# Seven block products instead of eight for two of the three outputs of a convolution mixer's input projection, on half of the tokens

## The chip, the cores and the metric

The kernel runs on all 8 cores of one Trainium2 chip. Each core computes one of the eight sequences of the batch, with the same program and without talking to the others. The metric is the device time in microseconds of the slowest core; the kernel before takes 1376.19 us, the median of three runs (1375.19 to 1377.46).

## The reference, cut to what matters

A trunk of two layers. Layer 0 mixes tokens with gated linear attention, layer 1 with a short gated convolution; each is followed by a gated feed-forward network (FFN) with its own convolution of width 3. Sizes: 2048 tokens per core, width 1024, FFN width 2816. The change concerns the short convolution mixer of layer 1:

```python
def _rmsnorm(x, g):
    y = xf * lax.rsqrt(jnp.mean(xf * xf, axis=-1, keepdims=True) + RMS_EPS)
    return (y * g.astype(jnp.float32)).astype(x.dtype)

def _short_conv_mixer(x, w_in, conv_w, w_out):
    # y = W_out( B * conv_w3( C * (W_in x) ) )
    b_gate, c_gate, h = jnp.split(x @ w_in, 3, axis=-1)
    return (b_gate * _causal_dwconv(c_gate * h, conv_w)) @ w_out

# layer 1:
h = _rmsnorm(x, b_norm[j])
x = x + _short_conv_mixer(h, b_w_in[j], b_conv[j], b_w_out[j])
```

So for every channel and token three numbers come out of the input projection, called b, c and h here (h is named x in the changed code). The product z = c * h goes through a convolution over the token and its two predecessors (three taps), the result is multiplied by b, and the output projection follows.

## The kernel before

All activations stay on the core. `X` holds the residual (float32, 16 tiles of 128 tokens), `xn` the normed activations turned so that channels lie on partitions (bf16, 8 slices of 128 channels by 2048 tokens), `hh` the hidden activations, `wring` a ring of 16 weight slots that POOL's queue fills, `PS` the eight banks of PSUM (each 128 by 512 float32). The order of the work on every engine is written out by hand: each of PE, ACT and DVE runs one list of instructions strictly in order, and semaphores tie the lists together. An instruction that waits holds up everything behind it on its engine.

The stage of the convolution mixer comes in the middle of the program, after the third down projection of layer 0's FFN (L1081) and before the FFN of layer 1 (L1002). It works on *items*: one item is 128 output channels by 512 tokens, so there are 8 times 4, 32 in all, numbered m = 4 * channel slice + token quarter. For each item

- PE (`pe_conv`, L1154) makes b, c and h, in this order, each one bank of PSUM and 8 matmuls of 128x128 by 128x512;
- ACT (`act_conv`) copies c (L1481) and b (L1484) from PSUM, carries the last two tokens' z over from the item before (L1487, the *halo*), waits for z, and makes the third tap from it (L1489);
- DVE (`dve_conv`) multiplies the copied c by h straight from PSUM, which gives z (L1983), waits for ACT's tap, adds the two other taps (L1985, L1988), and multiplies by b (L1992), which gives one piece of `hh`.

PE takes the banks in turn. Before it writes one again it waits for the reader of what stood there eight outputs ago (semaphores `v_add`, `a_b`, `a_c`, `v_z`). The output projection (L1167) then makes 16 tiles of 128 tokens, two banks each; DVE adds them to `X` (L1528) and norms each tile for the next stage (L1632), ACT having made its sum of squares (L1217) and scale (L1225, L1227). The same engines do this at the start of the stage, for the tiles of the down projection before it: PE starts on the convolution mixer while DVE and ACT still add, norm and turn the last tiles.

In its FFN stages the kernel already uses Strassen's scheme in Winograd's form: a 2 by 2 block product made of seven products of half size instead of eight. There DVE makes the sums of weights (L1831, bf16, 1024 elements per partition) and of normed activations (L1845 to L1856, 2048 elements), ACT copies first results out of PSUM (L1444), and DVE adds later ones to them (L1947 to L1957).

POOL's queue loads the weights of the stage in four blocks of 256 output channels for each of b, c and h (L692), half of the ring at a time, and the output projection's rows after them (L696).

## Time and profile before

| | |
|---|---|
| median of three runs | 1376.19 us (1375.19 to 1377.46) |
| the profiled execution's own time | 1374.89 us |
| its span, slowest core (core 3) | 1373.4 us |
| spans of the eight cores | 1369.3 to 1373.4 us |
| granted clock, mean of each core | 0.995 to 0.997 |
| PE busy | 1344.8 us (98%), 6418 matmuls |
| DVE busy | 1030.0 us (75%) |
| ACT busy | 644.6 us (47%) |
| convolution mixer, input projection on PE | 715.77 to 881.53 us |
| its output projection on PE | 881.53 to 936.78 us |

The span is measured from the first to the last instruction of a core; the execution's own time has 1.5 us around it. Busy is the time in which an engine has an instruction in it. The granted clock is the share of the full TensorE clock that the chip let the engine have: 1.00 is the upper of its two levels (2.4 GHz), and a stretch partly at the lower one (1.2 GHz) shows a number between. A PE row of the timeline is a run of matmuls; the `379 ns` of one matmul in the page overlaps its neighbours, and what one costs in a row of them is the distance from start to start.

### The profile page before, as it was taken

The numbers are of one execution on the slowest core, as the hardware profiler recorded it, in microseconds if no ns is written. First come the engines' busy times: TensorE is split into PE (matmuls) and PEld (weight loads), VectorE is DVE, ScalarE is ACT, GpSimd is POOL, SyncE is SP. The second block draws the span as 40 slices with busy tenths as digits, with TensorE's granted clock in tenths as the row PEclk, the third lists the DMA queues.
The fourth block names the chain that finished last, engine by engine and source line by source line (L and its number), as shares of the span: only waits on it lengthen the run. The fifth ranks groups of instructions, "written<-read, shape, count | busy, mean of one in ns | idle before, by whom it ended". The sixth has DMA issues, their size and how long they took to land.

```text
span 1373.4 us, 20336 instructions; the slowest of 8 cores (1369.3 to 1373.4 us)
## 1 busy us (share of the span) xinstructions
PE 1344.8 (98%) x6418; PEld 604.9 (44%) x6418; DVE 1030.0 (75%) x1381; ACT 644.6 (47%) x1139; POOL 207.9 (15%) x319
## 2 busy tenths in 40 slices
PE   7999999999999999999999999999999999999997
PEld 3434444444444444444444444444444444444443
DVE  5766666667898788977795555676789888897778
ACT  5756775644530555035563333345452055503556
POOL 6222121201201121012000001000111012101200
PEclk9999999999999999999999999999999999999999
DMA  9986423925651764445555334256175166434525
GB/s 200 207 168 125 84 55 69 132 54 86 89 82 16 101 78 67 63 61 66 85 113 77 47 47 62 35 109 104 18 97 79 19 97 78 69 55 62 76 58 219
DMA packets 139641, 116.98 MB, mean 85 GB/s; under 512 B 85009, under 2 KB 118033, under 8 KB 139538
## 3 DMA queue, kind: packets, MB, share of 16 engines
q0 software_dynamic: 53552, 76.79, 37.9%
q1 hardware_dynamic: 85984, 38.90, 13.2%
q8 instruction: 54, 0.88, 0.3%
q14 instruction: 49, 0.40, 0.1%
q10 hardware_dynamic: 2, 0.00, 0.0%
HBM read 155.74 MB, written 8.39 MB: 120 GB/s over the span
## 4 chain that ended last, share of the span: by engine, by line
PE 75%; DVE 8%; DMA 5%; issue 5%; ACT 4%; SPq 2%; POOL 1%; DVEq 0%; ACTq 0%; POOLq 0%
PE PS L1002 18%; PE PS L1019 15%; PE PS L1133 13%; PE PS L1154 12%; PE PS L1081 5%; PE PS L856 4%; PE PS L1167 4%; PE PS L911 3%; DVE ffn_ga L1865 3%; DMA wring<-a_w_in 3%; DVE ffn_ga L1869 2%; SPq L449 1%; PE PS L773 1%; ACT ffn_ga L1429 1%; DMA gl_ot<-gl_of 1%
## 5 line engine op out<-in xcount | busy, mean ns | idle before, releaser
L1002 PE MATMUL PS<-xn,wring 128*128 128x512 bf16 x1664 | 362.7, 379 | 0.0
L1002 PEld LDWEIGHTS PS<-xn,wring 128*128 128x128 bf16 x1664 | 162.8, 98 | 196.3 <-issue 0.2
L1154 PE MATMUL PS<-xn,wring 128*128 128x512 bf16 x768 | 165.9, 379 | 0.0
L1429 ACT ACTIVATE ffn_ga<-ffn_ga 128x1024 f32<-128x1024 f32 x88 | 93.0, 1057 | 151.6 <-DVE ffn_ga L1869 151.5
L1444 ACT ACTIVATE ffn_ga<-PS 128x512 f32<-128x512 f32 x72 | 42.8, 595 | 226.0 <-PE PS L1019 226.0
L1584 DVE TENSOR_TENSOR X<-X,PS 128x512 f32<-128x512 f32 x224 | 139.5, 682 | 6.6 <-PE PS L1133 6.3
L1019 PE MATMUL PS<-xn,wring 128*128 128x512 bf16 x576 | 130.2, 379 | 0.0
L1154 PEld LDWEIGHTS PS<-xn,wring 128*128 128x128 bf16 x768 | 75.1, 98 | 90.6
L1133 PE MATMUL PS<-wring,hh 128*128 128x512 bf16 x512 | 113.1, 379 | 1.8 <-DVE hh L1909 1.8
L1528 DVE TENSOR_TENSOR X<-X,PS 128x512 f32<-128x512 f32 x128 | 84.2, 683 | 29.8 <-PE PS L911 16.8
L1909 DVE TENSOR_TENSOR hh<-ffn_ga,PS 128x1024 bf16<-128x1024 f32 x52 | 63.5, 1221 | 49.4 <-ACT ffn_ga L1429 49.2
L1217 ACT ACTIVATE xtm<-X 128x1024 bf16<-128x1024 f32 x68 | 71.9, 1057 | 58.8 <-DVE X L1528 49.6
L1019 PEld LDWEIGHTS PS<-xn,wring 128*128 128x128 bf16 x576 | 56.4, 98 | 68.0
L567 POOL DMA_DIRECT2D wring<-f_w_up x40 | 22.1, 560 | 414.7 <-PE PS L1002 183.8
L1081 PE MATMUL PS<-wring,hh 128*128 128x512 bf16 x384 | 83.2, 379 | 0.0
L1133 PEld LDWEIGHTS PS<-wring,hh 128*128 128x128 bf16 x512 | 49.8, 98 | 63.1 <-issue 3.7
L580 POOL DMA_DIRECT2D wring<-f_w_up x36 | 43.5, 1443 | 215.8 <-DMA wring<-f_w_up 215.8
L1632 DVE SCALAR_TENSOR_TENSOR xtm<-X,rst,gamma 128x1024 bf16<-128x1024 f32 x48 | 61.4, 1280 | 10.5 <-ACT rst L1227 7.0
L1865 DVE SCALAR_TENSOR_TENSOR ffn_ga<-ffn_ga,vecs_sb 128x1024 f32<-128x1024 f32 x44 | 56.4, 1281 | 13.8 <-ACT ffn_ga L1421 13.0
L1865 DVE SCALAR_TENSOR_TENSOR ffn_ga<-ffn_ga,gl_misc 128x1024 f32<-128x1024 f32 x44 | 56.4, 1281 | 13.6 <-ACT ffn_ga L1421 12.4
L856 PE MATMUL PS<-wring,xn 128*128 128x512 bf16 x256 | 60.5, 380 | 1.7 <-ACT gl_v L1284 1.7
L1697 DVE SCALAR_TENSOR_TENSOR gl_s<-gl_s,gl_dec,PS 128x256 f32<-128x256 f32 x124 | 52.7, 476 | 12.1 <-ACT gl_sb L1300 5.1
(162 smaller groups left out, 1919.5 us busy)
## 6 DMA issues: line engine op xcount, KB each, us to landing
wring<-f_w_up POOLq DMA_DIRECT2D x80, 256.0 KB, 8.5
wring<-f_w_up POOLq DMA_DIRECT2D x40, 512.0 KB, 9.5
wring<-f_w_down POOLq DMA_DIRECT2D x44, 256.0 KB, 9.5
X<-x SPq DMA_DIRECT2D x16, 512.0 KB, 4.5
out<-X SPq DMA_DIRECT2D x16, 512.0 KB, 2.6
wring<-b_w_in POOLq DMA_DIRECT2D x12, 512.0 KB, 9.8
X<-x POOLq DMA_DIRECT2D x8, 512.0 KB, 15.9
wring<-a_w_in POOLq DMA_DIRECT2D x8, 256.0 KB, 14.7
```

The source lines that it names most:

```text
L856: ins = mm(PS[:, b, :], XN[:, kc, i * 128:(i + 1) * 128], w(kc), start=(kc == 0), stop=(kc == KC - 1))
L1002: ins = mm(self.PS[:, b0 + t, :], w[:, gu, 2 * jb + kc // 4, kc % 4 * 128:(kc % 4 + 1) * 128], self.XN[:, kc, c:c + 512], start=(kc == 0), ...
L1019: ins = mm(PS[:, bank, :], w[:, gu, slot, k * 128:(k + 1) * 128], right(k), start=(start and k == 0), stop=(k == 3), skip_group_check=(not ...
L1081: ins = mm(self.PS[:, banks[k % 8], :], self.H[:, c, i * 128:(i + 1) * 128], self.row(("d", layer, t, c))[:, n * 512:(n + 1) * 512], start ...
L1133: ins = mm(self.PS[:, banks[q], :], left, right, start=(n == 0 and r in (0, 1, 3)), stop=(n == 3), skip_group_check=(r in (2, 4, 5, 6)))
L1154: ins = mm(self.PS[:, PBC[q % 8], :], w[:, kc, (j % 2) * 128:(j % 2 + 1) * 128], self.XN[:, kc, tt * 512:(tt + 1) * 512], start=(kc == 0), ...
L1217: scalar.activation(squared, src, AF.Square, scale=1.0 / 32.0, accum_out=ss).then_inc(self.a_ss, 1)
L1429: self.nc.scalar.activation(A[:], A[:], AF.Silu).then_inc(self.a_silu, 1)
L1528: self.nc.vector.tensor_tensor(xs, xs, self.PS[:, b, :], ALU.add).then_inc(self.v_add, 1)
L1584: vector.tensor_tensor(xs, xs, self.PS[:, banks[q], :], ALU.add).then_inc(self.v_add, 1)
L1865: self.nc.vector.scalar_tensor_tensor(A[:], G[:, 1:1025], self.vcol("f_conv%d1" % layer, j), A[:], ALU.mult, ALU.add).then_inc(self.v_t1, 1)
L1909: vector.tensor_tensor(self.H[:, hj, hh * 1024:(hh + 1) * 1024], A[:], self.PS[:, bu:bu + 2, :], ALU.mult).then_inc(self.v_h, 1)
```

## The change

The 32 items become eight groups of four. Group g has the weights of block g // 2 (256 channels, two slices r) and the token half g % 2 (1024 tokens, two quarters t); its item i is slice i // 2 and quarter i % 2.

Even groups (the first half of the tokens) are *plain*: for every item PE makes c, b and h with 8 matmuls each, as before but with c first. Odd groups (the second half) are *quads*: h still takes 8 matmuls for each of the four items (`conv_x`), but c and b of all four items come from the seven block products of Winograd's form. A product is 4 matmuls (half of the 1024 input channels), there are 7 for c and 7 for b, 14 in all, in seven pairs. Their left and right sides are partly sums: four sums of weights per block (`conv_weight_sum`, 1024 elements of bf16, made on DVE in the plain group ahead of the quad), and sums of the normed activations (`conv_norm_sum`, three of 2048 elements and two of 1024, made once, in group 0). ACT copies eight results of the products out of PSUM, with sign, and DVE adds six others to them; only then does DVE run the quad's four items. Buffers: z and b of an item now have four each (`CZ`, `CB`, in the memory of `ffn_ga` and `xtm`), the tap two (`CA`).

The waits are on single banks and buffers. A bank of h is free when the z of the same item of the group before is made (`v_z`). The loads of the next weights, which waited for all three outputs of a block, now wait for the last h of it (`p_x`, four per group).

```diff
+CONV_Q, CONV_X = PB[4:8], PB[2:4] + PB[0:2]
+
+
+def conv_plain(g):
+
+    return g % 2 == 0
...
+        for g in range(8):
+            if conv_plain(g):
+                self.pe_conv_plain(g)
+            else:
+                self.pe_conv_quad(g)
         for i in range(NTT):
-            pe.wait_ge(self.v_y, 28 + i // 4 + 1)
+            pe.wait_ge(self.v_y, 28 if i < 8 else 31 + (i - 8) // 4)
...
+        if g:
+            pe.wait_ge(self.v_z, 4 * (g - 1) + i + 1)
...
+                bank = CONV_Q[2 * (i % 2) + which]
+                if i >= 2:
+                    pe.wait_ge((self.a_c, self.a_b)[which], pi - 1)
+                elif g == 0:
...
+                    pe.wait_ge(self.a_cq, 8 * (g // 2 - 1) + 7 + which)
+                else:
+                    pe.wait_ge(self.v_cq, 6 * (g // 2 - 1) + 5 + which)
+                pe.wait_ge(*self.W["c", blk, sg][1:])
...
+        def product(bank, left, right, start):
+            for k in range(4):
+                ins = self.nc.tensor.matmul(PS[:, bank, :], left(k), right(k), start=(start and k == 0), stop=(k == 3),
+                                            skip_group_check=(not start))
+            ins.then_inc(self.p_cq, 1)
...
+        for which, bank in enumerate((ga, ua)):
+            pe.wait_ge((self.a_c, self.a_b)[which], earlier + 1)
+            product(bank, raw(which, 0, J0), lambda k: XN[:, k, FIRST], True)
+        pe.wait_ge(self.v_cws, 4 * q + 2)
+        pe.wait_ge(self.v_cxs, 1)
+        for which, bank in enumerate((gb, ub)):
+            pe.wait_ge((self.a_c, self.a_b)[which], earlier + 2)
+            product(bank, summed(which, self.CS3), lambda k: self.CX3[:, k, :], True)
+        pe.wait_ge(self.v_cws, 4 * q + 3)
+        pe.wait_ge(self.v_cxs, 2)
+        for which, bank in enumerate((ga, ua)):
+            pe.wait_ge(self.a_cq, 8 * q + 1 + which)
+            product(bank, summed(which, self.CS2), lambda k: self.CX2[:, k, :], False)
+        self.conv_x(g, 0)
+        pe.wait_ge(self.v_cxs, 5)
+        for which, bank in enumerate((gb, ub)):
+            pe.wait_ge(self.a_cq, 8 * q + 3 + which)
+            product(bank, raw(which, 4, J1), x4, False)
+        for which, bank in enumerate((ga, ua)):
+            pe.wait_ge(self.a_cq, 8 * q + 5 + which)
+            product(bank, summed(which, self.CS1), lambda k: self.CX1[:, k, :], False)
+        for which, bank in enumerate((gb, ub)):
+            pe.wait_ge(self.v_cq, 6 * q + 1 + which)
+            product(bank, raw(which, 4, J0), lambda k: XN[:, 4 + k, FIRST], True)
+        pe.wait_ge(self.v_cws, 4 * q + 4)
+        for which, bank in enumerate((ga, ua)):
+            pe.wait_ge(self.v_cq, 6 * q + 3 + which)
+            product(bank, summed(which, self.CS4), lambda k: XN[:, 4 + k, SECOND], False)
+        for i in range(1, 4):
+            self.conv_x(g, i)
...
+    def conv_halo(self, k, products, taps):
+
+        self.act.wait_ge(self.v_z, products)
+        if taps:
+            self.act.wait_ge(self.v_c0, taps)
+        src = self.CZ[k - 1] if k % 2 else self.CZ[k + 1]
+        self.nc.scalar.copy(self.CZ[k][:, 0:2], src[:, 512:514]).then_inc(self.a_z, 1)
+        self.n_halo += 1
...
+        act.wait_ge(self.v_z, n + 1)
+        if n >= 2:
+            act.wait_ge(self.v_y, n - 1)
+        self.nc.scalar.activation(self.CA[n % 2], self.CZ[k][:, 2:514], AF.Copy,
+                                  scale=self.vcol("b_conv2", 2 * (n // 8) + k // 2)).then_inc(self.a_a, 1)
...
+            act.wait_ge(self.p_conv, 2 * pi + 1)
+            if g:
+                act.wait_ge(self.v_c0, n - 3)
+                act.wait_ge(self.a_z, self.n_halo)
+            scalar.copy(self.CZ[i][:, 2:514], self.PS[:, CONV_Q[2 * (i % 2)], :]).then_inc(self.a_c, 1)
+            act.wait_ge(self.p_conv, 2 * pi + 2)
+            if g:
+                act.wait_ge(self.v_y, n - 3)
+            elif i:
+                act.wait_ge(*self.turned(NB + 12 + i))
+            scalar.copy(self.CB[i], self.PS[:, CONV_Q[2 * (i % 2) + 1], :]).then_inc(self.a_b, 1)
+            if i % 2:
+                self.conv_halo(i, n, n - 3 if g else 0)
+            self.conv_tap2(n, i)
+
...
+        def copied(n, out, bank, scale):
+            act.wait_ge(self.p_cq, 14 * q + n)
+            scalar.activation(out, self.PS[:, bank, :], AF.Copy, scale=scale).then_inc(self.a_cq, 1)
+
+        def free(k):
+            act.wait_ge(self.v_y, 4 * (g - 1) + k + 1)
+
+        self.conv_halo(0, 4 * (g - 1) + 2, 4 * (g - 1) + 1)
+        free(0)
+        copied(1, Z[0][:, 2:514], ga, 1.0)
+        copied(2, B[0], ua, 1.0)
+        self.conv_halo(2, 4 * (g - 1) + 4, 4 * (g - 1) + 3)
+        free(3)
+        act.wait_ge(self.a_z, self.n_halo)
+        copied(3, Z[3][:, 2:514], gb, 1.0)
+        copied(4, B[3], ub, 1.0)
+        copied(5, Z[2][:, 2:514], ga, -1.0)
+        copied(6, B[2], ua, -1.0)
+        copied(13, Z[1][:, 2:514], ga, 1.0)
+        copied(14, B[1], ua, 1.0)
+        for i in range(4):
+            n = 4 * g + i
+            if i % 2:
+                self.conv_halo(i, n, 0)
+            self.conv_tap2(n, i)
...
+        n = 4 * g + i
+        j, tt = 2 * (g // 2) + i // 2, 2 * (g % 2) + i % 2
+        Z, A, B = self.CZ[i], self.CA[n % 2], self.CB[i]
+        dve.wait_ge(self.p_x, n + 1)
+        vector.tensor_tensor(Z[:, 2:514], Z[:, 2:514], self.PS[:, CONV_X[i], :], ALU.mult).then_inc(self.v_z, 1)
+        dve.wait_ge(self.a_a, n + 1)
+        vector.scalar_tensor_tensor(A, Z[:, 1:513], self.vcol("b_conv1", j), A, ALU.mult, ALU.add).then_inc(self.v_c1, 1)
+        dve.wait_ge(self.v_c1, n + 1)
+        vector.scalar_tensor_tensor(A, Z[:, 0:512], self.vcol("b_conv0", j), A, ALU.mult, ALU.add).then_inc(self.v_c0, 1)
+        dve.wait_ge(self.v_c0, n + 1)
+        vector.tensor_tensor(self.H[:, j, tt * 512:(tt + 1) * 512], A, B, ALU.mult).then_inc(self.v_y, 1)
...
+        a11, a12 = w[:, :, 0:4, 0:128], w[:, :, 4:8, 0:128]
+        a21, a22 = w[:, :, 0:4, 128:256], w[:, :, 4:8, 128:256]
+        out, left, right = ((self.CS1, a21, a22), (self.CS3, a11, a21), (self.CS2, self.CS1, a11),
+                            (self.CS4, self.CS2, a12))[which]
+        for sg in range(2):
+            dve.wait_ge(*self.W["c", blk, sg][1:])
+        if blk:
+            dve.wait_ge(self.p_cq, 14 * blk)
+        if which == 2:
+            dve.wait_ge(self.v_cws, 4 * blk + 1)
+        elif which == 3:
+            dve.wait_ge(self.v_cws, 4 * blk + 3)
+        self.nc.vector.tensor_tensor(out, left, right, ALU.add).then_inc(self.v_cws, 1)
...
+        for i in range(4):
+            n, pi = 4 * g + i, 4 * (g // 2) + i
+            dve.wait_ge(self.a_c, pi + 1)
+            if i % 2 == 0:
+                self.nc.vector.memset(self.CZ[i][:, 0:2], 0.0)
+            dve.wait_ge(self.a_b, pi + 1)
+            self.conv_item(g, i)
+            if i == 0:
+                if g == 0:
+                    self.conv_norm_sum(0)
+                self.conv_weight_sum(g // 2, 0)
+                self.conv_weight_sum(g // 2, 1)
+            elif i == 1:
+                if g == 0:
+                    self.conv_norm_sum(1)
+                self.conv_weight_sum(g // 2, 2)
+                if g == 0:
+                    self.conv_norm_sum(2)
+            elif i == 2:
+                self.conv_weight_sum(g // 2, 3)
+                if g == 0:
+                    self.conv_norm_sum(3)
...
+        def add(products, copies, buf, bank, op):
+            dve.wait_ge(self.p_cq, 14 * q + products)
+            dve.wait_ge(self.a_cq, 8 * q + copies)
+            vector.tensor_tensor(buf, buf, PS[:, bank, :], op).then_inc(self.v_cq, 1)
+
+        add(7, 5, Z[2][:, 2:514], gb, ALU.add)
+        add(8, 6, B[2], ub, ALU.add)
+        add(9, 6, Z[3][:, 2:514], ga, ALU.subtract)
+        add(10, 6, B[3], ua, ALU.subtract)
+        add(11, 6, Z[0][:, 2:514], gb, ALU.add)
+        add(12, 6, B[0], ub, ALU.add)
+        dve.wait_ge(self.v_cq, 6 * q + 6)
+        dve.wait_ge(self.a_cq, 8 * q + 8)
         for i in range(4):
+            self.conv_item(g, i)
```

How the order on three engines changes, at the places where a plain group passes into a quad. In the names, `ffn_ga` and `xtm` hold z, b and the taps, `hh` the items' results, `PS` is PSUM, `gl_sr0`, `gl_sr1`, `gl_v` and `gl_of` are the four sums of weights, `gl_sb`, `gl_s`, `gl_ot`, `gl_mask` and `gl_misc` the sums of normed activations; `a_convquadcopy` counts ACT's copies of products, `v_conv_z` the z, `v_conv_y` the finished items.

DVE before, two items in a row (one z, two taps, one product with b each):

```order
L1983 TENSOR_TENSOR ffn_ga<-ffn_ga,PS 128x512 [waits a_conv_c,p_conv]
L1985 SCALAR_TENSOR_TENSOR ffn_ga<-ffn_ga,vecs_sb 128x512 [waits a_conv_tap2]
L1988 SCALAR_TENSOR_TENSOR ffn_ga<-ffn_ga,vecs_sb 128x512 [waits v_conv_tap1]
L1992 TENSOR_TENSOR hh<-ffn_ga 128x512 [waits v_conv_tap0,a_conv_b]
L1983 TENSOR_TENSOR ffn_ga<-ffn_ga,PS 128x512 [waits a_conv_c,p_conv]
L1985 SCALAR_TENSOR_TENSOR ffn_ga<-ffn_ga,vecs_sb 128x512 [waits a_conv_tap2]
L1988 SCALAR_TENSOR_TENSOR ffn_ga<-ffn_ga,vecs_sb 128x512 [waits v_conv_tap1]
L1992 TENSOR_TENSOR hh<-ffn_ga 128x512 [waits v_conv_tap0,a_conv_b]
```

DVE in the changed kernel, the first items of the plain group of block 1:

```order
L2164 TENSOR_TENSOR ffn_ga<-ffn_ga,PS 128x512 [waits a_conv_b,p_conv_x]
L2166 SCALAR_TENSOR_TENSOR ffn_ga<-ffn_ga,vecs_sb 128x512 [waits a_conv_tap2]
L2168 SCALAR_TENSOR_TENSOR ffn_ga<-ffn_ga,vecs_sb 128x512 [waits v_conv_tap1]
L2170 TENSOR_TENSOR hh<-ffn_ga 128x512 [waits v_conv_tap0]
L2189 TENSOR_TENSOR gl_sr0<-wring 128x1024 [waits d_ring0,d_ring2,p_convquad]
L2189 TENSOR_TENSOR gl_sr1<-wring 128x1024
L2164 TENSOR_TENSOR ffn_ga<-ffn_ga,PS 128x512 [waits a_conv_c,a_conv_b,p_conv_x]
L2166 SCALAR_TENSOR_TENSOR xtm<-ffn_ga,vecs_sb,xtm 128x512 [waits a_conv_tap2]
L2168 SCALAR_TENSOR_TENSOR xtm<-ffn_ga,vecs_sb,xtm 128x512 [waits v_conv_tap1]
L2170 TENSOR_TENSOR hh<-xtm,ffn_ga 128x512 [waits v_conv_tap0]
L2189 TENSOR_TENSOR gl_v<-gl_sr0,wring 128x1024 [waits v_convweightsums]
L2220 MEMSET ffn_ga 128x2 [waits a_conv_c]
```

The items' four instructions are the same, and two sums of weights now stand behind the first item and one behind the second (and one more behind the third).

ACT before, two items in a row (copy of c, copy of b, halo, third tap):

```order
L1481 COPY ffn_ga<-PS 128x512 [waits p_conv]
L1484 COPY ffn_ga<-PS 128x512
L1487 COPY ffn_ga<-ffn_ga 128x2
L1489 ACTIVATE ffn_ga<-ffn_ga,vecs_sb 128x512 [waits v_conv_z]
L1481 COPY ffn_ga<-PS 128x512 [waits p_conv]
L1484 COPY ffn_ga<-PS 128x512 [waits v_conv_y]
L1487 COPY ffn_ga<-ffn_ga 128x2
L1489 ACTIVATE ffn_ga<-ffn_ga,vecs_sb 128x512 [waits v_conv_z]
```

ACT in the changed kernel, from the last item of a plain group into the quad:

```order
L1631 COPY ffn_ga<-PS 128x512 [waits p_conv,v_conv_tap0]
L1637 COPY xtm<-PS 128x512 [waits p_conv]
L1607 COPY ffn_ga<-ffn_ga 128x2
L1616 ACTIVATE xtm<-ffn_ga,vecs_sb 128x512 [waits v_conv_z,v_conv_y]
L1607 COPY ffn_ga<-ffn_ga 128x2 [waits v_conv_tap0]
L1652 ACTIVATE ffn_ga<-PS 128x512 [waits p_convquad] x2
L1607 COPY ffn_ga<-ffn_ga 128x2 [waits v_conv_tap0]
L1652 ACTIVATE ffn_ga<-PS 128x512 [waits v_conv_y,a_conv_halo,p_convquad]
L1652 ACTIVATE xtm<-PS 128x512 [waits p_convquad]
```

The copies of the quad's first products (L1652) stand behind the third tap of the plain group's last item (L1616), which waits for that item's z.

PE before, four outputs in a row:

```order
L1154 MATMUL PS<-xn,wring 128x512 [waits d_xturned0,d_xturned1,d_xturned2,a_conv_c]
L1154 MATMUL PS<-xn,wring 128x512 x7
L1154 MATMUL PS<-xn,wring 128x512 [waits v_conv_z]
L1154 MATMUL PS<-xn,wring 128x512 x7
L1154 MATMUL PS<-xn,wring 128x512 [waits a_conv_b]
L1154 MATMUL PS<-xn,wring 128x512 x7
L1154 MATMUL PS<-xn,wring 128x512 [waits a_conv_c]
L1154 MATMUL PS<-xn,wring 128x512 x7
```

PE in the changed kernel, the start of a quad's products and its first h:

```order
L1248 MATMUL PS<-xn,wring 128x512 [waits a_conv_c]
L1248 MATMUL PS<-xn,wring 128x512 x3
L1248 MATMUL PS<-xn,wring 128x512 [waits a_conv_b]
L1248 MATMUL PS<-xn,wring 128x512 x3
L1248 MATMUL PS<-gl_sb,gl_sr1 128x512 [waits v_convweightsums,a_conv_c]
L1248 MATMUL PS<-gl_sb,gl_sr1 128x512 x3
L1248 MATMUL PS<-gl_sb,gl_sr1 128x512 [waits a_conv_b]
L1248 MATMUL PS<-gl_sb,gl_sr1 128x512 x3
L1248 MATMUL PS<-gl_s,gl_v 128x512 [waits v_convweightsums,a_convquadcopy]
L1248 MATMUL PS<-gl_s,gl_v 128x512 x3
L1248 MATMUL PS<-gl_s,gl_v 128x512 [waits a_convquadcopy]
L1248 MATMUL PS<-gl_s,gl_v 128x512 x3
```

Where PE waited for one reader of each bank, its third pair of products (L1248, from `gl_s` and `gl_v`) now waits for ACT's copies of the first pair, made 16 matmuls before.

## Rows read from the trace of the kernel before

**Rows 1.** The page's first part: busy us, share of the span, instructions.

```profile
PE 1344.8 (98%) x6418; PEld 604.9 (44%) x6418; DVE 1030.0 (75%) x1381; ACT 644.6 (47%) x1139; POOL 207.9 (15%) x319
```

**Rows 2.** Timeline, PE around the stage: start us, us, engine, line, operation, count.

```profile
699.80 16.13 PE L1081 MATMUL PS<-wring,hh 128*128 128x512 bf16 x74
715.77 165.92 PE L1154 MATMUL PS<-xn,wring 128*128 128x512 bf16 x768
881.53 55.42 PE L1167 MATMUL PS<-wring,hh 128*128 128x512 bf16 x256
936.78 55.42 PE L1002 MATMUL PS<-xn,wring 128*128 128x512 bf16 x256
```

**Rows 3.** Waits in 700 to 945 us: waiter, releaser: us, times, longest.

```profile
ACT ffn_ga L1489 <- DVE ffn_ga L1983: 43.9, 32, 1.5
...
DVE ffn_ga L1983 <- PE PS L1154: 32.5, 30, 1.1
DVE ffn_ga L1985 <- ACT ffn_ga L1489: 29.4, 32, 0.9
```

**Rows 4.** Timeline, DVE at the stage's first items; idle before in brackets.

```profile
721.16 1.28 DVE L1632 SCALAR_TENSOR_TENSOR xtm<-X,rst,gamma 128x1024 bf16<-128x1024 f32 x1 [1.01 <-ACT rst L1227]
722.37 0.68 DVE L1983 TENSOR_TENSOR ffn_ga<-ffn_ga,PS 128x512 f32<-128x512 f32 x1
...
723.98 0.75 DVE L1985 SCALAR_TENSOR_TENSOR ffn_ga<-ffn_ga,vecs_sb 128x512 f32<-128x512 f32 x1 [0.92 <-ACT ffn_ga L1489]
724.83 0.75 DVE L1988 SCALAR_TENSOR_TENSOR ffn_ga<-ffn_ga,vecs_sb 128x512 f32<-128x512 f32 x1
725.76 0.69 DVE L1992 TENSOR_TENSOR hh<-ffn_ga 128x512 bf16<-128x512 f32 x1 [0.17 <-ACT ffn_ga L1484]
726.40 0.69 DVE L1983 TENSOR_TENSOR ffn_ga<-ffn_ga,PS 128x512 f32<-128x512 f32 x1
```

**Rows 5.** Timeline, ACT at the same items.

```profile
720.92 0.59 ACT L1481 COPY ffn_ga<-PS 128x512 f32<-128x512 f32 x1
...
723.15 0.73 ACT L1489 ACTIVATE ffn_ga<-ffn_ga,vecs_sb 128x512 f32<-128x512 f32 x1 [1.15 <-DVE ffn_ga L1983]
724.66 0.59 ACT L1481 COPY ffn_ga<-PS 128x512 f32<-128x512 f32 x1 [0.78 <-PE PS L1154]
725.14 0.59 ACT L1484 COPY ffn_ga<-PS 128x512 f32<-128x512 f32 x1
725.62 0.21 ACT L1487 COPY ffn_ga<-ffn_ga 128x2 f32<-128x2 f32 x1
```

**Rows 6.** Groups by form, DVE's bf16 sums: busy us, mean ns, idle before.

```profile
L1831 DVE TENSOR_TENSOR wring<-wring 128x1024 bf16<-128x1024 bf16 x36 | 24.7, 686 | 0.4
...
L1851 DVE TENSOR_TENSOR xn<-xn 128x2048 bf16<-128x2048 bf16 x2 | 2.4, 1218 | 0.0
```

**Rows 7.** Timeline, DVE, two bf16 sums in a row in layer 0's FFN.

```profile
344.17 0.69 DVE L1536 TENSOR_TENSOR gl_sr<-hh 128x1024 bf16<-128x1024 bf16 x1
344.77 0.69 DVE L1831 TENSOR_TENSOR wring<-wring 128x1024 bf16<-128x1024 bf16 x1
```

**Rows 8.** Timeline, PE, a wait on the second of those sums, then pairs of products.

```profile
345.71 1.89 PE L1019 MATMUL PS<-gamma,wring 128*128 128x512 bf16 x8 [0.63 <-DVE wring L1831]
347.43 1.89 PE L1019 MATMUL PS<-xtm,wring 128*128 128x512 bf16 x8
349.16 1.89 PE L1019 MATMUL PS<-gl_ot,wring 128*128 128x512 bf16 x8
```

**Rows 9.** Timeline, PE, two waits close together in the first stage.

```profile
92.08 0.63 PE L903 MATMUL PS<-gl_sb,X 128*64 128x256 bf16 x8 [2.08 <-ACT gl_sb L1300]
93.60 0.59 PE L856 MATMUL PS<-hh,xn 128*128 128x512 bf16 x2 [0.89 <-DVE gl_of L1707]
```

**Rows 10.** Windows around them, core 3: busy us by engine, PEclk, DMA, GB/s.

```profile
88.00:92.00 4.00, 2.00 (x10) 0.69 (x7) 2.09 (x5) 3.07 (x6) 1.23 (x2) 1.00 1.08 218
92.00:96.00 4.00, 3.03 (x16) 1.36 (x17) 3.43 (x7) 1.90 (x8) 0.66 (x2) 0.78 0.16 29
96.00:100.00 4.00, 4.00 (x16) 1.63 (x15) 2.54 (x9) 1.17 (x2) 1.09 (x1) 0.79 0.66 51
```

**Rows 11.** Timeline, DVE where the output projection begins.

```profile
885.80 1.88 DVE L1528 TENSOR_TENSOR X<-X,PS 128x512 f32<-128x512 f32 x3
888.70 0.69 DVE L1528 TENSOR_TENSOR X<-X,PS 128x512 f32<-128x512 f32 x1 [1.03 <-PE PS L1167]
```

**Rows 12.** The page's DMA issues: count, KB each, us to landing.

```profile
wring<-b_w_in POOLq DMA_DIRECT2D x12, 512.0 KB, 9.8
```

**Rows 13.** Timeline, DVE adding products from PSUM in an FFN quad.

```profile
349.50 0.69 DVE L1949 TENSOR_TENSOR gl_mask<-gl_mask,PS 128x512 f32<-128x512 f32 x1 [0.17 <-PE PS L1019]
350.29 0.69 DVE L1951 TENSOR_TENSOR ffn_ga<-ffn_ga,PS 128x512 f32<-128x512 f32 x1
351.16 0.69 DVE L1953 TENSOR_TENSOR gl_misc<-gl_misc,PS 128x512 f32<-128x512 f32 x1 [0.17 <-PE PS L1019]
```

189 lines of the change are left out of this document (130 added, 59 removed).

## The prediction

> **What bounds the kernel now.** I read the page's first part, then PE's timeline around the changed stage, then the waits there, then the timelines of DVE and ACT over the first items. The first part says PE is busy 98% of the span and DVE 75% [rows 1]. An average says nothing about one stage, so the second view decides: from 715.77 to 881.53 us PE runs the 768 matmuls of the mixer's input projection in one unbroken piece, with the stages before and after joined to it without a gap [rows 2]. One matmul costs (881.53 - 715.77) / 768 = 0.2158 us from start to start. So PE alone sets the end here, a matmul taken away gives 0.216 us back, and any wait put into PE is added in full: nothing behind it has slack to swallow it.
>
> The third view says how near the other two engines are. Over 32 items DVE waits 32.5 us for PE, about 1 us per item, and 29.4 us for ACT's tap, which is 0.92 us in every item; ACT waits 43.9 us for DVE's z [rows 3]. The wait for PE is room. The wait for the tap is not: z goes from DVE to ACT and the tap comes back, inside each item, with DVE standing still. The fourth view gives the price of an item when DVE is behind, as it is at the stage's start, where it still norms tiles until 722.4: z starts at 722.37, the taps at 723.98 and 724.83, the product with b at 725.76, the next z at 726.40 [rows 4]. That is 4.03 us per item on DVE, of which 0.92 and 0.17 are waits that belong to the item's own chain. PE needs 24 x 0.2158 = 5.18 us per item. DVE has 1.15 us to spare per item, 9.2 us per eight items, and the change spends out of that.
>
> **The change on PE alone.** Each quad has 14 products of 4 matmuls and 4 h of 8, together 88 instead of 96. Four quads save 32 matmuls, 32 x 0.2158 = 6.9 us. A plain group and a quad together are 184 matmuls, 39.7 us, in which DVE must now do the following.
>
> **What DVE gets.** Eight items at 4.03 are 32.2 us. Four sums of weights: a bf16 sum of 1024 elements takes 0.69 us [rows 6] and the next instruction starts 0.60 after it [rows 7], so 2.4 us per plain group. Six additions per quad from PSUM, which in the FFN's quads come 0.79 to 0.87 us apart, paced by PE's products [rows 13]. And, once, in group 0, three sums of normed activations of 2048 elements at 1.22 [rows 6], 1.13 from start to start, and two of 1024: 3 x 1.13 + 2 x 0.60 = 4.6 us. Pure work would be 38.4 us of 39.7 and fit. But DVE can't work through it freely, and that is the forecast's core.
>
> **The closed chain.** ACT's list puts the copies of the quad's first products behind the third tap of the plain group's last item, and that tap waits for DVE's z of this item, which stands behind everything DVE does in the plain group. PE's third pair of products accumulates onto the banks of the first pair and waits for just these copies. So PE's third pair waits for DVE to reach the last plain item.
>
> First quad. DVE starts item 0 at 722.37 as before, since its norm work is unchanged. Up to item 3 it has three items (12.09), the activation sums (4.59) and four weight sums (2.40): item 3 starts at 741.45. ACT's tap starts 0.78 after z's start (723.15 against 722.37 [rows 4, 5]). Tap 0.73, halo 0.21 and copy 0.59 in a row overlap by about 0.10 each (724.66 to 725.14 for a copy of 0.59) [rows 5], 1.33 in all, to 743.56. PE answers a semaphore late: the second sum of rows 7 ends at 344.77 + 0.69 = 345.46 and the matmul that waits for it starts at 345.71 [rows 8], 0.25 later. So the third pair starts at 743.81. PE arrives there after 96 + 16 matmuls, at 715.77 + 112 x 0.2158 = 739.94. It waits 3.9 us.
>
> From one quad's third pair to the next's. From the third pair to the fourteenth product: 10 products and one h, 48 matmuls, 10.36 us. ACT's copy of the last product starts 0.26 later (the second item's c ends with matmul 40, at 724.40, and its copy starts at 724.66), takes 0.59, and DVE answers in 0.10 (the tap ends at 723.88, its reader starts at 723.98 [rows 4, 5]): 11.31. Then DVE runs the quad's four items and three of the next plain group, 7 x 4.03 = 28.21, and four weight sums, 2.40; then as above 0.78 + 1.33 + 0.25 = 2.36. Sum 44.28 us, against 39.71 that PE needs. PE loses 4.57 us per round, three times, 13.7 us. (A part of it, about 1 us, will show one pair earlier, where PE waits for the copy of the last plain item's c, which stands behind the tap before it. It is the same lateness and isn't added.)
>
> Sum: 3.9 + 13.7 - 6.9 = +10.7 us.
>
> **The rest.** Copies of the third to sixth product wait for the last plain item to leave its buffers (`v_y`), 3.3 us after its z; ACT then has them done before PE, which has the third pair and an h in between (16 matmuls, 3.45 us), comes to the fifth pair; nothing is added, within 0.5 us. The halo's and the buffers' other waits are on things finished an item earlier. The activation sums read tiles turned after the last norm, whose work on DVE starts at 721.16 and lasts 1.28 [rows 4]; item 0 lies between, 4.03 us, so I cost this wait at nothing; without that cover it would be up to 1 us, once. Weights: each 512 KB load lands 9.8 us after issue [rows 12], three or so in a row against a round of 40 us, issued when the block's last h is made: no cost.
>
> The end: in the last quad the third pair starts at 743.81 + 3 x 44.28 = 876.65, DVE's items at 887.96, done at 904.08. PE starts the output projection at 876.65 + 72 x 0.2158 = 892.19, and needs the first addition into `X` at its ninth bank, 64 matmuls later, 906.00. The addition is done at about 905.0. It fits by 1 us. Before, additions began at 885.80, 4.3 us after the projection did [rows 2, 11]; that cushion is gone, but a DVE tile of 2.4 us (two additions, one norm) against PE's 3.45 us catches up. I add nothing; a miss costs 1 us at most.
>
> The new weight sums read runs of 128 elements out of 256, where the sums in the trace read runs of 512. The lower bound is 0.69 us, as measured; the upper is an unpacked pass, for which the nearest row is an operation on 512 float32 at 0.68 to 0.75 [rows 4], twice that length less its overlap, about 1.3. I take 0.69, since those sums are the same operation, type and size. The Trainium skill ("VectorE: DVE Perf Modes", section "Mode 2x_1P — pack two bf16 into one 32-bit read") asks for 16-bit elements next to each other and 4-byte alignment only, which a run of 128 has. By it the sum stays as it is; no run here has yet shown such a run length.
>
> The profiled execution took 1374.89 us; with +10.7 it would take 1385.6. The median of the runs lies 1.3 us above it, so I forecast 1386.9, rounded to 1387 us, 0.8% slower.
>
> **Rivals.** A difference under 0.2% (2.8 us) can't be told from none here.
>
> 1. *The clock falls in the new waits.* In the first stage core 3 waits 2.08 us and, after a short piece of work, 0.89 [rows 9], and the granted clock behind it is 0.78 and 0.79 in two windows of 4 us, a mixture of the upper and the lower level [rows 10]. That lost 4 x 0.22 + 4 x 0.21 = 1.7 us of work. The new waits, 3.9 and three of 4.6, are longer but stand in dense work. One such fall in each makes 4 x 1.7 = 6.9 us more, 1394 us; one or two, 1389 to 1390. For: the row. Against: only one stretch shows it. The Trainium skill ("TensorE: Matmul & The Clock Gate", section "HAM oscillation — how this bites in real kernels") says that idle time between bursts of matmuls drops the clock and that the next burst then starts at half speed. By that rule this rival is the case in every long wait. Chance 0.15.
>
> 2. *DVE keeps up.* If the tap's 0.92 us hid itself (ACT's tap starting while DVE does something else), an item would be 3.11 us and a round 44.3 - 7 x 0.92 = 37.9, below PE's 39.7: only 3.9 - 2.8 = 1.1 us of waiting would be left in the first quad, net -5.8, 1370 us. Against: z, tap and sum follow each other in the changed list as before. It decides where a round falls to 40.7 us (stalls 3.9 + 3 x 1.0 = the 6.9 saved), 3.6 us less than my sum, 0.5 us per item. Chance 0.08, and 0.04 that it ends within 0.2%.
>
> 3. *The weight sums run unpacked.* 0.6 us more for each of four per plain group, 2.4 in each of four rounds, +9.6: 1396 us. Chance 0.05.
>
> 4. *The seven products aren't fewer matmuls in time*, because accumulations of 4 would not run at 0.216: the FFN's quads have them, and a pair of 8 matmuls starts 1.73 us after the one before there [rows 8], 0.216 each, so this falls. Chance 0.01, counted with the slower cases.
>
> **Numbers.** My own case has 0.67: slower, 1383 to 1390, since 0.1 us in an item moves the sum by 7 x 0.1 x 3 + 0.3 = 2.4 us. With rival 1 above and half of rival 2 below, the range is 1379 to 1396. Slower by over 0.2%: 0.67 + 0.15 + 0.05 + 0.01 = 0.88; within 0.2%: 0.04; faster: 0.08.
>
> **What will show it.** PE's row for the stage breaks four times, before the pair that reads `gl_s` and `gl_v`, with ACT's copy named as releaser, first at about 740 us for 3.9 us, then about 44.3 us apart (not 39.7). PE has 32 matmuls fewer. DVE's idle time before its taps stays 0.92 us each, 29 us in all, and its wait for PE's h goes from 32.5 to almost nothing in the items. The stage's second half begins at about 892 instead of 881.5 us. Weight sums at 0.69. Wrong would be: no gap before that pair, or gaps of another releaser; a round of 40 us; weight sums of 1.3 us; a granted clock under 1.00 in the stage, which would be rival 1.

## The result, and the profile after

| | before | after |
|---|---|---|
| median, measured side by side | 1375.69 us (six runs) | 1392.15 us (six runs) |
| ratio, 95% interval | 1 | 1.0103 [1.0088, 1.0118] |
| the profiled execution's own time | 1374.89 us | 1391.40 us |
| spans of the eight cores | 1369.3 to 1373.4 us | 1382.5 to 1389.9 us |
| input projection on PE, by core | 165.76 us on each | 177.84 to 183.64 us |
| output projection on PE | 55.25 us | 55.25 us |

The kernel became slower by about 14 us, or 1.0%. Here and below a median is over all runs of a kernel, while ratios and intervals leave out those that a slower state of the chip had lengthened (two of the changed kernel's six here; its other four took 1389.9 to 1392.7 us). The loss lies in the changed stage, which is 12.1 to 17.9 us longer; the output projection behind it has its old length.

The first part of the page after, and the granted clock in 40 slices:

```profile
span 1389.9 us, 20440 instructions; the slowest of 8 cores (1382.5 to 1389.9 us)
PE 1343.8 (97%) x6386; PEld 602.1 (43%) x6386; DVE 1057.6 (76%) x1426; ACT 643.1 (46%) x1139; POOL 207.8 (15%) x319
PEclk9999999999999999999998999999999999999999
```

Beside [rows 1], PE has 32 matmuls fewer, as forecast, and is yet busy for only 1.0 us less, where 32 matmuls are 6.9: the rest is for the most part matmuls that ran slower. One slice has an 8 in the clock's row; the same row of before had none. The engine totals say no more, so we go to the stage.

The waits of PE in the stage and in the output projection, first on core 2, the core with the shortest span, where they are least mixed with the clock (waiter, releaser: us in total, times, longest):

```profile
PE PS L1248 <- ACT ffn_ga L1652: 11.9, 4, 3.5
PE PS L1248 <- ACT ffn_ga L1631: 2.9, 3, 1.0
```

Before, PE had not one wait here. L1248 is the product of a quad; L1652 is ACT's copy of a quad's first products, L1631 its copy of a plain item's c. So the two waits that the prediction named are there, with these releasers: four long ones before the quad's third pair, and three short ones one pair ahead. The timeline of PE at the second quad, same core (start us, us, instruction, count, idle before):

```profile
781.45 1.89 PE L1248 MATMUL PS<-gl_sb,gl_sr 128*128 128x512 bf16 x8 [0.98 <-ACT ffn_ga L1631]
786.12 1.89 PE L1248 MATMUL PS<-gl_s,gl_v 128*128 128x512 bf16 x8 [2.79 <-ACT ffn_ga L1652]
787.85 1.89 PE L1201 MATMUL PS<-xn,wring 128*128 128x512 bf16 x8
```

and at the third quad:

```profile
829.92 1.01 PE L1248 MATMUL PS<-gl_s,gl_v 128*128 128x512 bf16 x2 [2.79 <-ACT ffn_ga L1652]
```

(The trace lacks the record of the third matmul of this pair, so the row ends after two; they ran at the lower clock.) From one third pair (786.12) to the next (829.92) are 43.80 us, where PE's own work is 39.71. The reader sees why in DVE's timeline over a quad's first two items, here still on core 2. An item is z (L2164), two taps added (L2166, L2168), and the product with b (L2170):

```profile
757.63 0.68 DVE L2164 TENSOR_TENSOR ffn_ga<-ffn_ga,PS 128x512 f32<-128x512 f32 x1
759.23 0.75 DVE L2166 SCALAR_TENSOR_TENSOR xtm<-ffn_ga,vecs_sb,xtm 128x512 f32<-128x512 f32 x1 [0.92 <-ACT xtm L1616]
760.08 0.75 DVE L2168 SCALAR_TENSOR_TENSOR xtm<-ffn_ga,vecs_sb,xtm 128x512 f32<-128x512 f32 x1
760.94 0.69 DVE L2170 TENSOR_TENSOR hh<-xtm,ffn_ga 128x512 bf16<-128x512 f32 x1
761.55 0.68 DVE L2164 TENSOR_TENSOR ffn_ga<-ffn_ga,PS 128x512 f32<-128x512 f32 x1
```

There is no wait for PE any more, so DVE is the engine that is behind; yet it stands still 0.92 us in each item for ACT's tap, as in [rows 4]. What PE's third pair then waits for is in ACT's timeline:

```profile
784.68 0.72 ACT L1616 ACTIVATE xtm<-ffn_ga,vecs_sb 128x512 f32<-128x512 f32 x1 [2.80 <-DVE ffn_ga L2164]
785.31 0.18 ACT L1607 COPY ffn_ga<-ffn_ga 128x2 f32<-128x2 f32 x1
785.39 1.07 ACT L1652 ACTIVATE ffn_ga<-PS 128x512 f32<-128x512 f32 x2
```

The tap of the plain group's last item waits for DVE's z, and the copies of the quad's products stand behind that tap. The first of the two copies in the last row is done about 0.6 us after 785.39, and PE starts at 786.12. This is the closed chain of the prediction.

Core 1, the slowest, has the same waits from the second quad on, longer ones in the first, and other matmuls behind them. Its second and third pair and the h behind them in the first quad, and the third pair in the second and in the third quad:

```profile
739.32 2.50 PE L1248 MATMUL PS<-gl_sb,gl_sr 128*128 128x512 bf16 x8 [2.42 <-ACT ffn_ga L1631]
745.21 3.57 PE L1248 MATMUL PS<-gl_s,gl_v 128*128 128x512 bf16 x8 [3.38 <-ACT ffn_ga L1652]
748.57 2.94 PE L1201 MATMUL PS<-xn,wring 128*128 128x512 bf16 x8
...
791.71 3.53 PE L1248 MATMUL PS<-gl_s,gl_v 128*128 128x512 bf16 x8 [2.79 <-ACT ffn_ga L1652]
...
837.15 1.89 PE L1248 MATMUL PS<-gl_s,gl_v 128*128 128x512 bf16 x8 [2.79 <-ACT ffn_ga L1652]
```

Eight matmuls take 1.89 us at the upper level of 2.4 GHz. In the first and second quad they take 3.57 and 3.53, near to twice that, which is the lower level of 1.2 GHz; in the third quad, behind a wait of the same 2.79 us, 1.89. The windows of core 1 around the four third pairs say the same (length, busy us of PE, PEld, DVE, ACT and POOL with their instructions, PEclk, DMA share, GB/s):

```profile
738.00:750.00 12.00, 7.30 (x20) 2.56 (x21) 6.79 (x10) 5.80 (x13) 0.00 (x0) 0.60 0.50 66
...
785.00:800.00 15.00, 11.23 (x44) 4.42 (x43) 7.84 (x12) 5.81 (x13) 0.00 (x0) 0.89 0.01 2
...
830.00:842.00 12.00, 8.23 (x38) 3.47 (x37) 6.77 (x12) 5.70 (x13) 0.00 (x0) 1.00 0.00 0
...
875.00:888.00 13.00, 9.23 (x37) 3.62 (x36) 6.41 (x10) 5.65 (x13) 0.00 (x0) 0.87 0.01 2
```

So the stage's length comes apart into three terms. 736 matmuls are 736 x 0.2158 = 158.83 us. The waits are the idle time that the trace shows plus 0.165 each, since the idle time is counted from the modelled end of a matmul of 0.38 us and not from where the next one could start at 0.2158. What is left is matmuls at the lower clock.

| | core 2 (shortest span) | core 1 (longest) |
|---|---|---|
| 736 matmuls | 158.8 | 158.8 |
| waits (14.8 and 17.1 shown, and 7 and 8 x 0.165) | 16.0 | 18.4 |
| rest: clock | 3.1 | 6.4 |
| stage | 177.9 | 183.6 |
| more than before (165.8) | 12.1 | 17.9 |

Worked out in the same way, three cores lost about 3 us to the clock and five 5.7 to 6.4. The metric takes the slowest.

The waits differ by core too, and only in the first quad. DVE makes its first z at different times after the stage's start, here on core 2 (stage from 712.81) and core 1 (stage from 714.25):

```profile
719.53 0.68 DVE L2164 TENSOR_TENSOR ffn_ga<-ffn_ga,PS 128x512 f32<-128x512 f32 x1
...
724.09 0.68 DVE L2164 TENSOR_TENSOR ffn_ga<-ffn_ga,PS 128x512 f32<-128x512 f32 x1
```

These are 6.72 and 9.84 us; the other cores have 6.59 to 8.67. The first quad's third pair starts 21.12 us after that z on every core, so core 1 has it 3.12 us later in the stage than core 2. In the trace of the kernel before the first z also came 6.45 to 8.67 us after the stage's start, and no core's stage was longer for it.

Last, DVE's work by form from 705 to 950 us, core 1 (count, then busy us, mean ns, idle before):

```profile
L2166 DVE SCALAR_TENSOR_TENSOR xtm<-ffn_ga,vecs_sb,xtm 128x512 f32<-128x512 f32 x16 | 12.0, 752 | 15.3 <-ACT xtm L1616 15.3
...
L2189 DVE TENSOR_TENSOR gl_sr<-wring 128x1024 bf16<-128x1024 bf16 x8 | 5.1, 684 | 0.0
...
L2201 DVE TENSOR_TENSOR gl_sb<-xn 128x2048 bf16<-128x2048 bf16 x1 | 1.2, 1218 | 0.0
```

Sums of weights (L2189) and of activations (L2201) took what [rows 6] said. The wait for the tap is 15.3 us here and the same in the other half of the items (`ffn_ga`, 15.3): 30.6 us in 32 items.

### The profile page after: what moved, and what is told of

Same layout as the page of the kernel before. It is cut to its first block, busy times and chain, and to the rows that moved or that the text cites. A ratio compares the mean times of both kernels' runs of the same rounds, so it can differ in the third digit from the quotient of the medians.

```text
span 1389.9 us, 20440 instructions; the slowest of 8 cores (1382.5 to 1389.9 us)
## 1 busy us (share of the span) xinstructions
PE 1343.8 (97%) x6386; PEld 602.1 (43%) x6386; DVE 1057.6 (76%) x1426; ACT 643.1 (46%) x1139; POOL 207.8 (15%) x319
## 3 DMA queue, kind: packets, MB, share of 16 engines
q0 software_dynamic: 53552, 76.79, 38.4%
## 4 chain that ended last, share of the span: by engine, by line
PE 72%; DVE 13%; issue 6%; ACT 5%; DMA 2%; POOL 1%; DVEq 0%; ACTq 0%; SPq 0%; POOLq 0%
PE PS L1022 18%; PE PS L1039 15%; PE PS L1153 12%; PE PS L876 6%; PE PS L1101 5%; PE PS L1182 4%; PE PS L931 3%; PE PS L793 3%; PE PS L1248 3%; DVE ffn_ga L2043 3%; DVE ffn_ga L2047 2%; DVE ffn_ga L2164 1%; ACT ffn_ga L1551 1%; DMA wring<-a_w_in 1%; PE PS L1201 1%
## 5 line engine op out<-in xcount | busy, mean ns | idle before, releaser
L1022 PE MATMUL PS<-xn,wring 128*128 128x512 bf16 x1664 | 362.7, 379 | 0.0
L1022 PEld LDWEIGHTS PS<-xn,wring 128*128 128x128 bf16 x1664 | 162.8, 98 | 196.3 <-issue 0.2
L1039 PE MATMUL PS<-xn,wring 128*128 128x512 bf16 x576 | 130.2, 379 | 0.0
L1039 PEld LDWEIGHTS PS<-xn,wring 128*128 128x128 bf16 x576 | 56.4, 98 | 67.9
L2043 DVE SCALAR_TENSOR_TENSOR ffn_ga<-ffn_ga,vecs_sb 128x1024 f32<-128x1024 f32 x44 | 56.4, 1281 | 13.8 <-ACT ffn_ga L1543 13.0
L2047 DVE SCALAR_TENSOR_TENSOR ffn_ga<-ffn_ga,vecs_sb 128x1024 f32<-128x1024 f32 x44 | 56.5, 1284 | 4.9 <-DVE ffn_ga L2043 0.5
L1201 PE MATMUL PS<-xn,wring 128*128 128x512 bf16 x256 | 60.2, 384 | 0.0
```

The costliest lines, as they stand in the source:

```text
L1022: ins = mm(self.PS[:, b0 + t, :], w[:, gu, 2 * jb + kc // 4, kc % 4 * 128:(kc % 4 + 1) * 128], self.XN[:, kc, c:c + 512], start=(kc == 0), ...
L1039: ins = mm(PS[:, bank, :], w[:, gu, slot, k * 128:(k + 1) * 128], right(k), start=(start and k == 0), stop=(k == 3), skip_group_check=(not ...
L1201: ins = self.nc.tensor.matmul(self.PS[:, CONV_X[i], :], w[:, kc, r * 128:(r + 1) * 128], self.XN[:, kc, c:c + 512], start=(kc == 0), stop= ...
L2043: self.nc.vector.scalar_tensor_tensor(A[:], G[:, 1:1025], self.vcol("f_conv%d1" % layer, j), A[:], ALU.mult, ALU.add).then_inc(self.v_t1, 1)
L2047: self.nc.vector.scalar_tensor_tensor(A[:], G[:, 0:1024], self.vcol("f_conv%d0" % layer, j), A[:], ALU.mult, ALU.add).then_inc(self.v_t0, 1)
```

## The experiments

Seven kernels were run. The first four asked which of three things costs the time (the clock, DVE's load, or the place of ACT's copies) and what DVE's idle time is worth.

### 1. PE kept busy through the long waits

Theories: the clock falls in the waits (rival 1) against: the long stage is waits alone. The waits stay and are filled with matmuls whose product no one reads. (The added wait for `v_z` keeps the filling from overwriting an h that DVE has yet to read; the waits ahead of the later quads' second pairs stayed at 1.0 us.)

```diff
+        pe.wait_ge(self.v_z, 4 * (g - 1) + 1)
         for which, bank in enumerate((gb, ub)):
...
+        self.fill(14 if g == 1 else 12)
         for which, bank in enumerate((ga, ua)):
             pe.wait_ge(self.a_cq, 8 * q + 1 + which)
```

> The changed kernel with matmuls that nobody reads (14 in the first quad, 12 in each later one, of 512 columns, into the bank that the quad's first h overwrites afterwards) put where PE waits, ahead of the third pair of products. They fill most of the wait and nothing more: 12 x 0.216 = 2.6 us. Theory 'late copies and a falling clock': in the changed kernel 158.8 us of matmuls and about 15 us of waits make 174 us of the stage's 178 to 184; the other 4 to 8 us are the clock. Filled, PE's granted clock stays at 1.00 in the stage, it lasts about 159 + 15 = 174 us on every core, and the cores lie closer together; the kernel is 3 to 6 us faster than the changed one, about 1.006 to 1.008 of the kernel before. Rival 'lateness alone' (the rest is longer waits on some cores, and the clock only shows it): no change, 1.010, cores still 178 to 184 us. Rival 'the added matmuls cost': slower by up to 50 x 0.216 = 10.8 us, 1.018.

Measured: 1388.61 us, ratio 1.0086 [1.0071, 1.0102]. The profiled execution took 1385.25 us, its cores 1378.4 to 1383.4. The stage took 174.55 to 175.64 us on every core, where it had taken 177.84 to 183.64. The first quad on core 1:

```profile
738.36 1.89 PE L1253 MATMUL PS<-gl_sb,gl_sr 128*128 128x512 bf16 x8
740.09 3.19 PE L1237 MATMUL PS<-xn 128*128 128x512 bf16 x14
743.52 1.89 PE L1253 MATMUL PS<-gl_s,gl_v 128*128 128x512 bf16 x8 [0.24 <-ACT ffn_ga L1660]
```

and windows of that core over the same stretches as above:

```profile
738.00:750.00 12.00, 11.76 (x56) 5.16 (x55) 7.32 (x12) 4.00 (x10) 0.00 (x0) 1.00 0.16 21
...
785.00:800.00 15.00, 14.80 (x69) 6.59 (x68) 7.76 (x12) 5.62 (x12) 0.00 (x0) 1.00 0.00 1
...
875.00:888.00 13.00, 13.00 (x61) 5.92 (x62) 6.40 (x11) 4.44 (x10) 0.00 (x0) 1.00 0.00 1
```

L1237 is the filling. The third pair follows it at 1.89 us for eight matmuls, and the clock is 1.00 in all windows. With the chain untouched and the clock up, the stage is still 8.8 to 9.9 us longer than before (174.55 to 175.64 against 165.76), and the spread over the cores is 1.1 us instead of 5.8. Core by core it is 2.3 to 9.1 us shorter than in the changed kernel; not all of this is clock, since the first quad's waits differ from one execution to the next, on core 1 by 2.7 us. So the clock's fall is a cost of its own, beside the waits and not in their place. This rests on the traces: by the timed runs alone the intervals of the two ratios overlap, and the 3.5 us between the medians prove nothing. The three other runs behind the ratio lie 0.9 to 5.2 us above the profiled one, which no trace explains.

### 2. No sums of weights

If the chain goes through DVE's work, four sums fewer shorten each round by what they cost there.

```diff
-        pe.wait_ge(self.v_cws, 4 * q + 2)
...
-        self.nc.vector.tensor_tensor(out, left, right, ALU.add).then_inc(self.v_cws, 1)
+        pass
```

> The changed kernel without DVE's sixteen sums of weights (the products read what lies in those buffers, so c and b of the second half of the tokens are not the reference's) and without the waits for them. Theory 'DVE's list is what PE waits for, through ACT's tap': each plain group is 2.4 us shorter on DVE, the first wait falls from 3.5 to about 1.1 us and the later pairs of waits from 3.8 to about 1.2 us, 4.6 us in all instead of 15; waits that short leave the clock at 1.00, so the stage takes about 158.8 + 4.6 = 163.4 us instead of 178 to 184, and the kernel about 1373 us, 0.998 of before. Rival 'PE waits for ACT's own load or for a semaphore that has nothing to do with DVE's backlog': the waits stay near 2.8 us and the ratio near 1.010.

Measured: 1377.33 us, ratio 1.0015 [1.0004, 1.0025], where I had expected 0.998. The third pair of the second quad on core 3 starts at 784.55, that of the first quad here:

```profile
743.16 1.89 PE L1248 MATMUL PS<-gl_s,gl_v 128*128 128x512 bf16 x8 [1.51 <-ACT ffn_ga L1649]
```

The round is 41.39 us instead of 43.80: 2.41 less, four times the 0.60 at which these sums follow each other [rows 7]. Nothing hid them, and the chain's slope is confirmed. The later waits are 1.5 us on all cores (41.39 - 39.71 is 1.68, less the 0.165 that the modelled end hides). The stage took 164.9 to 165.9 us on seven cores, of which matmuls and waits leave nothing for the clock: none of these cores' 28 waits, of 0.8 to 1.8 us, has the lower level behind it. On the eighth the first z came 9.04 us after the stage's start, the first wait was 3.40 us, and the eight matmuls behind it took 3.35; its stage took 169.0. I had expected waits of 1.1 to 1.2 us and a stage of 163.4; the waits were longer, and one core had a late start, which was in no forecast of mine.

### 3. ACT's copies of the first products ahead of the tap

If the place of the copies were the cause, and not how late DVE is, then the two copies moved ahead of the last plain item's tap should take the wait away.

```diff
+            if i == 3:
+                self.quad_first_copies(g + 1)
...
-        self.conv_halo(0, 4 * (g - 1) + 2, 4 * (g - 1) + 1)
-        free(0)
-        copied(1, Z[0][:, 2:514], ga, 1.0)
-        copied(2, B[0], ua, 1.0)
```

> One thing moved on ACT: the halo and the two copies of a quad's first pair of products stand ahead of the third tap of the plain group's last item, not behind it. DVE's list is unchanged. Theory 'DVE is late as a whole and the tap is only the place where PE meets it': the third pair no longer waits, but the copies of the second pair (products 3 and 4) need the last plain item's buffers, so PE waits for them ahead of the fourth pair: about 2.6 us in the first quad and 2.0 later, with 0.7 before the second pair, 10.6 us in all instead of 15; about 1.006 of before. Rival 'the tap's place in ACT's list is the whole cause': no waits, the stage 159 us, 0.995 of before.

Measured: 1388.4 us, ratio 1.0093 [1.0079, 1.0106]: more than expected, and not to be told from the changed kernel's. The third pair has no wait any more. One pair and an h later PE waits, here in the second quad of core 3:

```profile
784.64 1.67 PE L1201 MATMUL PS<-xn,wring 128*128 128x512 bf16 x7
788.39 0.59 PE L1248 MATMUL PS<-gl_mask,wring 128*128 128x512 bf16 x2 [2.07 <-ACT ffn_ga L1664]
```

L1664 is the copy of the next two products, and it stands behind the same tap. The sum of waits by round went from 3.77 to 3.05 only, and the clock's part stayed (3.4 to 7.9 us by core). The lower level came behind 17 of the 24 later waits of 2.07 us. The place of one copy isn't the cause: as long as DVE is late, the next thing that depends on it stops PE. The miss of the expectation is that I took the wait for gone where it had only moved on.

### 4. The next item's z ahead of this item's sums

Rival 2 said what would happen if the 0.92 us hid itself. Here DVE makes z of item i + 1 before it adds the taps of item i, so ACT makes its tap while DVE works.

```diff
-            self.conv_item(g, i)
+            self.conv_z(g, i)
+            if i:
+                self.conv_item(g, i - 1)
...
+        self.conv_item(g, 3)
```

`conv_z` holds the product of c and h, which no longer stands in `conv_item`.

> DVE alone reordered: each item's z is made ahead of the taps of the item before it (z0, sums, z1, taps 0, sums, z2, taps 1, ...), in plain groups and quads, so that ACT's third tap is made while DVE works on something else. Same instructions, same number of matmuls as the changed kernel. Theory 'the 0.92 us in which DVE stands still for ACT's tap, eight times a round, is what makes the chain 3.8 us longer than PE's 39.7': an item falls from 3.93 to about 3.0 us, a round of DVE to about 33 us, PE does not wait at all, the clock stays 1.00, the stage takes 736 x 0.2158 = 158.8 us against 165.8 before, and the kernel is 6.9 us faster than the kernel before: 0.995. Rival 'quads can not be fed': other waits take the place (DVE's additions late for the sixth and seventh pair, or ACT's copies), 5 us or more of idle PE, ratio 0.999 or above.

Measured: 1372.43 us, ratio 0.9965 [0.9953, 0.9976]: faster than before. DVE's timeline, core 2 (L2159 is z, L2170 to L2174 the sums and the product):

```profile
760.10 0.68 DVE L2159 TENSOR_TENSOR ffn_ga<-ffn_ga,PS 128x512 f32<-128x512 f32 x1
760.70 0.74 DVE L2170 SCALAR_TENSOR_TENSOR xtm<-ffn_ga,vecs_sb,xtm 128x512 f32<-128x512 f32 x1
761.55 0.75 DVE L2172 SCALAR_TENSOR_TENSOR xtm<-ffn_ga,vecs_sb,xtm 128x512 f32<-128x512 f32 x1
762.40 0.69 DVE L2174 TENSOR_TENSOR hh<-xtm,ffn_ga 128x512 bf16<-128x512 f32 x1
763.02 0.68 DVE L2159 TENSOR_TENSOR ffn_ga<-ffn_ga,PS 128x512 f32<-128x512 f32 x1
```

An item takes 2.92 us instead of 3.95, with no idle time before the first tap. From the second quad on PE never waits. The first quad still has waits (0.7 to 2.0 us, then 0.37; on two cores, 1 and 2, also one of 2.9), and the stage took 160.3 to 165.8 us, so the 158.8 us without a wait that I had expected were reached on no core. One new wait shows at the start, in DVE's timeline on core 0:

```profile
718.70 0.68 DVE L2159 TENSOR_TENSOR ffn_ga<-ffn_ga,PS 128x512 f32<-128x512 f32 x1
...
722.02 1.23 DVE L2205 TENSOR_TENSOR gl_sb<-xn 128x2048 bf16<-128x2048 bf16 x1 [2.64 <-DMA xn<-xtm]
```

The first sum of activations reads tiles that a DMA has just turned. In the changed kernel item 0's sums lay between and covered it; here they stand behind it, and DVE loses 2.64 us, on the other cores 2.6 to 4.3. On cores 1 and 2, with the waits of 2.9 us, the first z also came late, 9.7 and 9.3 us after the stage's start.

### 5. And in the first quad more of h ahead of the pairs

This stands on top of experiment 4's edit. To give DVE its time in the first quad, where the activation sums come on top, PE makes two of the four h there before it needs the sums.

```diff
+        if g == 1:
+            self.conv_x(g, 0)
         pe.wait_ge(self.v_cws, 4 * q + 2)
...
+        if g == 1:
+            self.conv_x(g, 1)
         for which, bank in enumerate((ga, ua)):
...
-        self.conv_x(g, 0)
+        self.conv_x(g, 2 if g == 1 else 0)
...
```

> The kernel with each z ahead of the taps before it, and in the first quad alone two of PE's h moved forward: one ahead of the second pair of products, one ahead of the third. With the z ahead, PE waited only in the first quad, 0.7 to 5 us by core, for the work of group 0 (sums of activations, which in that kernel also wait 2.6 us for the last turned tile). Theory 'a one-time lateness of up to 3 us, which 16 matmuls of other work cover': no wait on any core, the stage 158.8 to 159.2 us on every core, granted clock 1.00, and the kernel about 6.9 us faster than the kernel before: 0.995. Rival 'the lateness is carried on': the wait appears later (fourth pair or the next plain group), stage 160 us or more, ratio 0.9965 as with the z ahead alone.

Measured: 1370.77 us, ratio 0.9961 [0.9947, 0.9975], the lowest median of all, though its interval and that of experiment 4 overlap. The window of PE over the stage, core 3:

```profile
715.00:875.00 160.00, 159.59 (x740) 72.07 (x739) 119.78 (x181) 62.24 (x131) 12.16 (x17) 1.00 0.38 55
```

The stage took 158.85 to 160.1 us by core. Four cores have 158.85, which is 736 x 0.2158: there PE is again the only bound, now with 32 matmuls fewer, and the stage is the full 6.9 us shorter than before. A fifth has 159.05 without a wait, and three still wait once or twice in the first quad (0.37 and at most 0.57 us), so the expected "no wait on any core" was missed by that much.

### 6. Only the order of h, z where it was

This tells whether more h ahead of the pairs would do without the change on DVE. All four quads have it.

```diff
+        self.conv_x(g, 0)
         pe.wait_ge(self.v_cws, 4 * q + 2)
...
+        self.conv_x(g, 1)
         for which, bank in enumerate((ga, ua)):
...
-        self.conv_x(g, 0)
+        self.conv_x(g, 2)
...
```

> The changed kernel with only PE's list altered: in every quad the first three h stand one each ahead of the second, third and fourth pair of products (before: one, ahead of the fourth). DVE and ACT are as in the changed kernel. Theory 'the round is as long as DVE's and ACT's part of it, wherever PE stands in the meantime': PE's waits move and are split (third pair about 0.9 us, a new wait of about 2.7 us in the plain group after the quad, one of 2 to 3 us at the output projection), their sum stays near 14 us; with no wait above 2.8 us the clock falls less often; ratio 1.006 to 1.010. Rival 'PE's order is at fault and h is cover': the waits shrink to less than 5 us in all, ratio about 0.998.

Measured: 1387.84 us, ratio 1.0083 [1.0067, 1.0099]. The waits moved into the plain group behind each quad, and two (0.91 and 2.09 us) into the output projection. On core 2:

```profile
768.41 4.87 PE L1229 MATMUL PS<-xn,wring 128*128 128x512 bf16 x14 [2.78 <-ACT ffn_ga L1633]
```

The windows before, around and behind this wait, same core:

```profile
750.00:762.00 12.00, 12.00 (x57) 5.42 (x56) 7.58 (x12) 2.72 (x5) 2.63 (x3) 1.00 0.33 38
762.00:775.00 13.00, 10.22 (x40) 4.14 (x39) 9.45 (x16) 4.26 (x9) 0.00 (x0) 0.87 0.66 88
775.00:800.00 25.00, 25.00 (x118) 11.35 (x116) 14.90 (x23) 9.04 (x19) 0.00 (x0) 1.00 0.00 1
```

The granted clock is 0.87 around the wait and 1.00 on both sides: it falls here too, behind 16 of 24 such waits, though I had expected it to fall less often. DVE's lateness is a sum, and PE pays it somewhere, whatever its own order is.

The price of a fall, though, depends on its place. Core 1 kept its clock at 1.00 in the whole stage, with these waits:

```profile
767.29 3.61 PE L1229 MATMUL PS<-xn,wring 128*128 128x512 bf16 x16 [2.77 <-ACT ffn_ga L1633]
785.73 1.89 PE L1248 MATMUL PS<-gl_s,gl_v 128*128 128x512 bf16 x8 [1.01 <-ACT ffn_ga L1654]
811.11 3.61 PE L1229 MATMUL PS<-xn,wring 128*128 128x512 bf16 x16 [2.78 <-ACT ffn_ga L1633]
```

From the first to the third of them are 43.82 us. On core 2, with a fall behind each long wait, the same distance is 44.34 (768.41 to 812.75), and the wait of 1.01 is absent. Of some 1.7 us of lower clock the round became 0.5 longer; the rest filled a wait that PE would have had anyway. In the changed kernel the fall came behind the third pair, where DVE waits for PE's products (15.9 us in 12 waits on core 2), and there it was paid in full (on core 1 837.15 - 791.71 = 45.44 us instead of 43.80).

### 7. The new loops with plain groups only

All the finer waits, the banks and the order of groups, but no quad and no sums.

```diff
 def conv_plain(g):
 
-    return g % 2 == 0
+    return True
...
```

The rest of the edit takes out the sums and fits the waits, the halo and the zeros ahead of a first token to eight plain groups.

> The changed kernel without the quads: all eight groups plain, so 768 matmuls, no sums, no products, no additions; what stays of the change are c before b, the order of the items by block and token half, four buffers for z and b, and waits on single banks. Theory 'only the quads cost': PE without a wait, the stage 165.8 us as before, ratio 1.000. Rival 'the new buffers, order or waits cost something by themselves': waits in PE and a ratio of 1.002 or above.

Measured: 1376.24 us, ratio 0.9998 [0.9988, 1.0009], and no wait of PE in the stage. These parts of the change cost and bring nothing.

## Why the prediction was right in direction and place, and where it was not

**Direction and place: right.** PE is the bound of this stage and any wait counts in full. The waits came before the third pair, with ACT's copy as releaser, and one pair ahead, as said: the long one on every core in every quad, the short one on every core from the second quad on. The range of 1379 to 1396 holds 1392.15.

**The likeliest case's own range, 1383 to 1390: missed.** The step that failed first is the weighing of rival 1, the clock, at 0.15. It didn't take the chain's place, it came on top of it: each of the eight cores lost 3.1 to 6.4 us to it, up to 1.7 for eight matmuls in 3.57 us instead of 1.89, and the slowest core, which sets the time, lost most. (Of its 6.4, the 0.6 lost in the second pair of the first quad only shortened the wait behind it.) My rival said 1389 to 1390 for one or two falls and 1394 for four, and the time lies between. I had the row for it [rows 10], and set it aside since the new waits stood in dense work; dense work around a wait doesn't protect.

By the traces of the eight cores the first wait at a third pair, of 3.4 to 4.0 us, was always followed by the lower clock; of the three later ones, 2.79 us each, one or two on every core, 13 of 24 in all (core 1: 3.57, 3.53, 1.89 and 3.28 us for the same eight matmuls; core 7: 3.43, 1.89, 3.37 and 1.89). In experiment 3 it was 17 of 24 behind waits of 2.07 us, in experiment 2 none behind waits of 0.8 to 1.8 us. The Trainium skill ("TensorE: Matmul & The Clock Gate", section "HAM oscillation — how this bites in real kernels") tells of waits of about 3 to 5 us between bursts of matmuls, after each of which the next burst starts at half speed. The trace agrees for the eight waits of 3.4 to 4.0 us, and for 13 of the 24 of 2.79 us, which are shorter than those of the page; behind the other 11 the eight matmuls took 1.89 us. With a fall in each of the four waits, the sum would have been the 1394 us of rival 1. Why one wait of 2.79 us is followed by a fall and the next doesn't have one stays open.

**The first wait: right on most cores, too short on the one that counts.** Forecast 3.9 us, and a third pair 28.04 us after the stage's start. On core 2 it is 740.65 - 712.81 = 27.84 after its start, with 3.50 us shown, 3.67 with what the modelled end hides:

```profile
712.81 3.62 PE L1229 MATMUL PS<-xn,wring 128*128 128x512 bf16 x16
...
740.65 3.55 PE L1248 MATMUL PS<-gl_s,gl_v 128*128 128x512 bf16 x8 [3.50 <-ACT ffn_ga L1652]
```

From the first z to the third pair it is 21.12 us on all cores, forecast 743.81 - 722.37 = 21.44. But the start of that z, 6.60 us after the stage's, I took from one core as if it were fixed. On cores 0 and 1 it was 8.67 and 9.84, their third pairs came 29.8 and 31.0 us after the stage's start, and the two waits of core 1's first quad are 6.1 us with what the modelled end hides. That is the second step that failed; it makes up 3.1 of the 5.8 us between the stages of cores 1 and 2. Before the change the same lateness cost nothing.

**The round: right in kind, 0.5 us high.** Forecast 44.28, measured 43.80 where the clock held from one pair to the next (core 2, second to third quad), thus a loss of 4.09 instead of 4.57 per round. The mis-sized term is the item: 4.03 us from [rows 4], while 3.92 to 3.98 are what items in the backlog take. The 0.17 us that the product with b waited in [rows 4] are gone, since ACT's copy of b was long there; the tap's wait is 0.92 in half of the items and 0.97 in the others. Seven items make the 0.5. From the last plain item's z to the third pair were 2.36 in the forecast and 786.12 - 783.85 = 2.27 in the trace:

```profile
783.85 0.68 DVE L2164 TENSOR_TENSOR ffn_ga<-ffn_ga,PS 128x512 f32<-128x512 f32 x1
```

The forecast's remark that pure work makes 38.4 us of 39.7 has two slips, on which the sum doesn't hang: it counts an item at 4.03 us, standing time included, and the six additions at some 0.64 us each, where the spacing given beside it is 0.79 to 0.87.

**The sum without the clock, on core 2.** 3.7 + 3 x 4.09 - 6.9 = +9.1, against +10.7 forecast. Experiment 1, in which the clock didn't fall, has the stage 8.8 to 9.9 us longer than before.

**The saving on PE: right.** 736 matmuls at 0.2158, and experiment 5 shows the 158.85 us with nothing else in them.

**Weight sums: right.** 0.684 us, so rival 3 falls, and the runs of 128 elements cost nothing. The Trainium skill ("VectorE: DVE Perf Modes", section "Mode 2×_1P — pack two bf16 into one 32-bit read") asks for neighbouring 16-bit elements and 4-byte alignment, and the trace agrees. Experiment 2 gives their price in the chain, 2.41 us per round.

**DVE keeps up (rival 2): rightly small, and right as a mechanism.** The tap's wait did not hide itself (30.6 us in 32 items, 29 forecast). Made to do so in experiment 4, the kernel took 1372.4 us, near to the 1370 of that rival.

**Costs taken at nothing.** The end of the stage: right, the output projection didn't wait in the changed kernel (55.25 us on all cores), and it did as soon as DVE's last items came later against PE (experiment 6). The activation sums' wait for the turned tiles: right at nothing as long as item 0 covers it, but I wrote up to 1 us without that cover, and experiment 4 shows 2.6 to 4.3.

## What to carry to other kernels

A change that takes work from the bound engine and gives it to one with "25% idle" must be priced with the receiver's period when it is behind, standing time in its own chain included: here 3.95 us per item and not the 2.92 of pure work. Before moving work there, take the ping-pong out of that chain (one item's first step ahead of the last item's rest): it turned +1.0% into -0.35%. A new wait of the matmul engine of some 3 us is to be priced with its length and, more often than not (21 of 32 here), some 1.5 us of lower clock behind it, if other engines wait for the matmuls that follow. And where a start time read from one core enters a sum, read it on all cores: its spread, which cost nothing as long as nothing waited, is paid on the slowest.

## What the runs showed of the hardware

- Waits of 2.8 to 4.0 us inside otherwise unbroken matmuls brought the granted clock down behind 21 of 32 of them, at a loss of 1.1 to 1.7 us in the first eight matmuls (3.03 to 3.57 us instead of 1.89); between the cores of one execution the whole loss differs by 3.3 us.
- The same happened behind 17 of 24 waits of 2.07 us (experiment 3) and behind none of 31 waits of 0.8 to 1.8 us (experiment 2).
- What a fall of the clock cost depended on what stood behind it: 1.64 us of a round in the changed kernel, where DVE waited for PE's products, and 0.5 in experiment 6, where the rest filled a later wait of PE.
- Matmuls that no one reads, put into the same waits, kept the clock at 1.00 and the eight cores lay within 1.1 us of each other in this stage.
- The exchange between DVE and ACT costs DVE 0.92 to 0.97 us of standing time for a tap of 0.72 us.
